# Reordering VectorE and ScalarE work in the state-space stage of a twelve-stage model kernel

### Which function is being tuned?

```python
def rms_norm(x, w):
    y = xf * lax.rsqrt(jnp.mean(xf * xf, axis=-1, keepdims=True) + NORM_EPS)
    return (y * w.astype(jnp.float32)).astype(x.dtype)

def ssd_mixer(z, xbc, dt_raw, conv_w, conv_b, dt_bias, a_log, d_skip, norm_w):
    ...
    xbc = jax.nn.silu(causal_depthwise_conv(xbc, conv_w, conv_b))      # conv width 4
    xs, bm, cm = jnp.split(xbc, [D_SSM, D_SSM + G * N], axis=-1)
    ...
    y_diag = jnp.einsum('bclsg,bclsgk,bcsgkp->bclgkp', cb, decay, xdt)
    states = jnp.einsum('bcsgn,bcsgk,bcsgkp->bcgkpn', bm, to_end, xdt)
    def step(h, inp):                                                  # over 4 chunks of 128 tokens
        s_c, d_c = inp
        return h * d_c[..., None, None] + s_c, h
    ...
    y_off = jnp.einsum('bclgn,bcgkpn,bclgk->bclgkp', cm, prev, jnp.exp(a_cum))
    y = y_diag + y_off + xs * d_skip.reshape(G, K)[:, :, None]
    y = y.reshape(bsz, seqlen, D_SSM) * jax.nn.silu(z)
```

### What was edited?

It makes three moves in the state-space stage. In the loop over the pairs, VectorE's `states(u)` is issued between the scaling of the x product of the next pair and its convolution `conv(u + 5, ...)`, where it was issued behind the convolution. ScalarE issues the first `z_silu(0)` ahead of the loop, before `conv_begun(5, ...)`. At the start, ScalarE writes `h_hi` (a Copy with a scale, as in its `norm` of the other stages) ahead of each square, where VectorE wrote it with a tensor_scalar; VectorE keeps `h_lo`, through `gained_lo`.

```diff
@@ ScalarE, ssd
                 for k in range(KD):
                     act.wait_ge(s_x[k], 16)
+                    if k == 0:
+                        act.wait_ge(s_par, 16)
+                    act.activation(h_hi[:, k, :], x[:, k, :], ACT.Copy, scale=param("norm_l1", k)).then_inc(s_hh, 1)
                     act.activation(norm_sq[:, k, :], x[:, k, :], ACT.Square).then_inc(s_sq, 1)
...
-                act.wait_ge(s_par, 16)
                 act.dma_start(par[:, first_params:], param_in[:, first_params:]).then_inc(s_gen, 16)
...
                 exps(0)
+                z_silu(0)
                 for u in range(7):
                     if u:
                         y_out(u - 1)
                     conv_begun(u + 5, 1, u + 1)
-                    if u == 0:
-                        z_silu(0)
@@ VectorE, ssd
+                dve.wait_ge(s_par, 16)
                 for k in range(KD):
                     dve.wait_ge(s_x[k], 16)
-                    if k == 0:
-                        dve.wait_ge(s_par, 16)
-                    gain = param("norm_l1", k)
-                    dve.tensor_scalar(h_hi[:, k, :], x[:, k, :], gain, None, ALU.mult).then_inc(s_hh, 1)
-                    settled().scalar_tensor_tensor(h_lo[:, k, :], x[:, k, :], gain, h_hi[:, k, :].bitcast(F32),
-                                                   ALU.mult, ALU.subtract).then_inc(s_h, 1)
+                    gained_lo("ssd", k)
...
                     if u < 7:
                         dve.wait_ge(s_px, u + 2)
                         scaled(1).then_inc(s_cs, 1)
+                    states(u)
+                    if u < 7:
                         conv(u + 5, 1, u + 1)
-                    states(u)
                     gated(u)
```

### Where does the old version spend its time?

One profiled execution on the slowest core, in us unless ns is written; L12 is line 12 of the kernel. 1 busy time (PEld: TensorE's weight loads), 2 busy tenths in 40 slices (PEclk: granted clock), 3 DMA queues, 4 the chain that ended last, 5 costly groups with the idle time before them and its releaser, 6 DMA issues.

```text
span 2951.8 us, 36496 instructions
## 1 busy us (share of the span) xinstructions
PE 2900.4 (98%) x13688; PEld 2339.6 (79%) x13688; DVE 1284.5 (44%) x1476; ACT 554.6 (19%) x784; POOL 1855.2 (63%) x1822
## 2 busy tenths in 40 slices
PE   8999999999989999999999999999999999999998
PEld 6778887888866777888888888888888777788887
DVE  6755445414455554423443314444244455443241
ACT  4450321000123442000111101210001444310000
POOL 5457548777752236767785566577777453577775
PEclk9999999999998999999999999999999999999999
DMA  4112212232220011222232222222322111122222
GB/s 151 58 58 86 72 58 100 86 106 100 78 83 32 23 43 65 92 92 100 91 122 74 83 100 72 72 100 86 106 95 90 68 57 57 58 100 87 105 91 87
DMA packets 38582, 242.35 MB, mean 82 GB/s; under 512 B 4288, under 2 KB 4672, under 8 KB 16608
## 3 DMA queue, kind: packets, MB, share of 16 engines
q1 hardware_dynamic: 37296, 237.19, 22.9%
q10 hardware_dynamic: 1200, 3.96, 0.4%
HBM read 239.04 MB, written 2.10 MB: 82 GB/s over the span
## 4 chain that ended last, share of the span: by engine, by line
PE 93%; DVE 3%; POOL 1%; ACT 1%; DVEq 1%; issue 1%; DMA 0%; ACTq 0%; POOLq 0%; SPq 0%
PE ps L400 65%; PE ps L427 12%; PE ps L1358 1%; PE ps L1327 1%; PE ps L1142 1%; PE ps L1159 1%; PE ps L1169 1%; PE ps L1285 1%; POOL w_lo L690 1%; PE ps L1344 1%; PE ps L1371 1%; PE ps L1275 1%; POOL w_hi L702 1%; PE ps L1130 0%; PE ps L1317 0%
## 5 line engine op out<-in xcount | busy, mean ns | idle before, releaser
L702 POOL CAST w_hi<-raw 128x512 fp32r<-128x512 f32 (+1 forms) x909 | 670.4, 753 | 1079.2 <-PE ps L400 861.3
L690 POOL TENSOR_TENSOR w_lo<-raw,w_hi 128x512 fp32r<-128x512 f32 (+1 forms) x909 | 1232.7, 1367 | 0.1
L400 PE MATMUL ps<-h_hi,w_hi 128*128 128x512 f32 x1904 | 753.8, 396 | 12.0 <-DVE h_lo L1823 9.2
L400 PE MATMUL ps<-h_hi,w_lo 128*128 128x512 f32 x1904 | 742.0, 390 | 0.0
L400 PE MATMUL ps<-h_lo,w_hi 128*128 128x512 f32 x1904 | 741.6, 389 | 0.0
L400 PEld LDWEIGHTS ps<-h_hi,w_hi 128*128 128x128 f32 x1904 | 357.8, 188 | 92.4 <-DVE h_lo L1823 10.0
L400 PEld LDWEIGHTS ps<-h_lo,w_hi 128*128 128x128 f32 x1904 | 358.0, 188 | 76.1 <-issue 4.1
L400 PEld LDWEIGHTS ps<-h_hi,w_lo 128*128 128x128 f32 x1904 | 357.7, 188 | 75.4
L400 PE MATMUL ps<-a_hi,w_hi 128*128 128x512 f32 x816 | 319.4, 391 | 3.9 <-DVE a_lo L1823 1.7
L400 PE MATMUL ps<-a_hi,w_lo 128*128 128x512 f32 x816 | 318.2, 390 | 0.0
L400 PE MATMUL ps<-a_lo,w_hi 128*128 128x512 f32 x816 | 318.0, 390 | 0.0
(11 more groups left out here) (294 smaller groups left out, 3618.0 us busy)
## 6 DMA issues: line engine op xcount, KB each, us to landing
raw<-weights SPq DMA_DIRECT2D x169, 1024.0 KB, 4.8
raw<-weights SPq DMA_DIRECT2D x64, 704.0 KB, 4.0
raw<-weights SPq DMA_DIRECT2D x8, 640.0 KB, 3.8
raw<-weights SPq DMA_DIRECT2D x8, 512.0 KB, 3.6
x<-x_in SPq DMA_DIRECT2D x8, 256.0 KB, 6.3
x_out<-x SPq DMA_DIRECT2D x1, 2048.0 KB, 6.3
scr<-phase_ret ACTq DMA_DIRECT2D x1, 1536.0 KB, 8.1
scr<-phase_mla ACTq DMA_DIRECT2D x1, 640.0 KB, 6.4
```

Of the source, the lines that this page charges most:

```text
L400: mm = pe.matmul(out_ap, a, b, start=(i == 0 and not begun), stop=(i == n - 1 and ended))
L690: pool.tensor_tensor(w_lo[:, slot, parts[j]], raw[:, slot, parts[j]], w_hi[:, slot, parts[j]].bitcast(F32), ALU.subtract).then_inc(s_split ...
L702: pool.tensor_copy(w_hi[:, slot, piece], raw[:, slot, piece]).then_inc(s_hi[j], 1)
```

### What were the times without the change?

| | |
|---|---|
| median of 3 executions | 2953.51 us (2953.43 to 2954.74) |
| the profiled execution | 2953.73 us, span 2951.8 us |
| PE (TensorE) busy | 2900.4 us, 98% of the span |
| DVE (VectorE) busy | 1284.5 us, 44% |
| ACT (ScalarE) busy | 554.6 us, 19% |
| POOL (GpSimd) busy | 1855.2 us, 63% |
| chain that ended last | PE 93%; DVE 3%; POOL 1%; ACT 1%; DVEq 1% |

### What was predicted before the run?

The prediction took TensorE, busy for 98% of the span, to set the time, so only ending its waits counts. Gains of 7.5 + 1.8 + 3.5 = 12.8 us gave 2940.7 us, with a range of 2937 to 2946 us.

### What happened to the run time?

Change in run time: -0.34%.

The changed kernel took 2944.42 us (median of 6, 2939.87 to 2946.17) against 2953.53 us for the kernel before (2953.43 to 2955.2). The ratio is 0.9966, with a 95% interval of 0.9955 to 0.9977. That is 9.1 us less; 12.8 us had been forecast, and 2944.42 us lies inside the range of 2937 to 2946 us. The profiled execution took 2946.17 us. The six times stand in two groups, three from 2939.87 to 2942.79 us and three from 2946.05 to 2946.17 us, and the median falls in the gap between them. So the interval is wide: it runs from 6.8 to 13.3 us less. The experiments and the traces have to tell what each move gave.

A forecast was written before the change was run, and what follows sets the result against it.

The forecast's parts named there:

- TensorE waits for the carried states in the pairs, and the move ends all of that, 7.5 us.: In the pairs, before L909: states come some 3.3 us sooner, ending the whole wait; 7.5 us, midway between 6.3 and 8.6.
- The later convolution has slack.: In the pairs on VectorE: the convolution comes later by 1.3 us or less, and the next turned x has slack for that.
- Silu of z ahead of the loop saves 1.8 us in pair 0.: In pair 0: TensorE waits 1.8 us for silu of z to free bank 0; issuing it after the exponentials saves that.
- ScalarE writing the upper part of x saves 3.5 us at the start.: At the start: `h_lo` is done near 17.3 us, while TensorE starts its last small product at 20.81 us; gives 3.5 us.
- Everything behind the stage shifts with it.: Behind the state-space stage: all work is TensorE's and shifts with the gains, 12.8 us in sum.

### Why was the prediction right in direction and 3.7 us too large?

**The measured gain, 9.1 us, is the two waits that TensorE lost in the state-space pairs.** Moving the carried states ahead of the next convolution, alone, took the kernel from 2953.39 to 2945.87 us, 7.5 us. With the first silu of z moved as well, and the old start, it took 2944.12 us, another 1.8 us. The whole change took 2944.42 us. The traces say the same: TensorE's first product behind the pairs starts at 199.61 us in the kernel before, at 192.04 us with the states moved, at 190.08 us with the silu moved too, and at 190.51 us in the whole change.

- *TensorE waits for the carried states in the pairs, and the move ends all of that, 7.5 us.* Right. The forecast took the middle of two readings of the wait, 6.3 us by matmuls and 8.6 us by weight loads, and the run with this move alone gave 7.5 us. In its trace no wait for the states is left, and the pairs are about 7.7 us shorter. The forecast gave no reason for the middle, so that the size fits this well is in part luck.
- *The later convolution has slack.* Right. In pair 2 it begins 1.45 us behind the scaling of its input, and 0.87 us behind it before, so it moved by 0.6 us and not by the states' 1.3 us. TensorE waits for nothing that follows from it in the pairs.
- *Silu of z ahead of the loop saves 1.8 us in pair 0.* Right. The silu now runs at 63.16 us, not at 70.12 us, and TensorE's wait of 1.8 us is gone. The difference of the two medians, 1.8 us, is small beside the 5 us by which single runs differ, so the traces carry this term: the first product behind the pairs comes 1.96 us earlier with it.
- *ScalarE writing the upper part of x saves 3.5 us at the start.* Wrong; this step failed, and it accounts for the miss. The start alone took 2952.99 us against 2953.20 us (ratio 0.9998, 0.9989 to 1.0007, so at most 3.2 us less), and putting the old start back in the changed kernel gave 2944.12 us against 2944.42 us. The forecast was right about the two other engines: the last lower part of x is done at 17.05 us. It then put TensorE's last small products right behind them and never priced TensorE itself, which needs 1.55 us for a tile, 0.86 us for the sum of squares and 0.69 us for three small products. That chain starts with the first square, and in the changed profile it ends where VectorE's used to end: the large products behind it begin at 21.61 us against 21.53 us before. The wait to be had was 1.33 us ahead of the last tile, and it stood in the very line of the timeline that gave the forecast its 20.81 us. That line is the first of the three small products of the last tile, and not TensorE's last one, which starts at 21.31 us.

  In this pair of profiles the wait was given back: the first square came 0.67 us later, and the clock rose to 2.4 GHz later too (the product of squares of the second tile took 1.91 us against 1.14 us), so the last product of squares started 1.59 us later, and the time from there to the large products was 1.51 us shorter. The first of these two is the change's doing. The second is not: two kernels with the old start had a late rise as well (1.91 us). With the old start, which VectorE ends, the large products began at 21.53, 21.55 and 21.66 us, whether the clock rose early or late; with the new one, which TensorE ends, at 20.78 us where it rose early (1.19 us) and at 21.40 and 21.61 us where it rose late. So in these profiles the new start gave between nothing and 0.75 us. With seven of the eight products of squares left out, the large products began 3.3 us earlier than in the changed kernel, and the kernel took 2940.42 us.
- *Everything behind the stage shifts with it.* Right as far as the medians tell: the gains of the two moves, 7.5 and 1.8 us, add up to 9.3 us, and the whole change gave 9.1 us. That they agree so closely is in part chance, since the six times of the changed kernel stand in two groups about the median and their interval runs from 6.8 to 13.3 us; alone it would not even exclude the 12.8 us that were forecast. In the one profiled pair of executions 9.1 us of lead became 7.5 us behind the four products of 16 rows that follow the pairs, where the clock stayed at 1.2 GHz for longer (a mean granted clock of 0.54 in the stretch from 195 to 200 us, against 0.78 from 205 to 210 us before). Such stretches differ in length from profile to profile; that they make the runs of one kernel differ by 3 to 9 us fits the profiles, but was not shown run by run.

The Trainium skill's page "TensorE: Matmul & The Clock Gate" (Part 1: The HAM clock gate) says that the point at which the clock rises varies from run to run with the state that the kernel's start happens to meet. The traces agree: with the same new start the product of squares of the second tile took 1.19 us in one profile, 1.87 us in another and 1.91 us in a third, and the large products began at 20.78, 21.40 and 21.61 us.

The Trainium skill's page "SBUF — State Buffer" (Who interferes with whom) says that VectorE and GpSimd share one pair of ports, and that a `tensor_scalar` of VectorE in a mode that uses both ports and an instruction of GpSimd shut each other out for a whole instruction. The trace agrees for the operation that was taken off VectorE, which is such a `tensor_scalar`: its 128x512 product with the channel weight took 0.48 us for tiles 1 to 3 (counted from 0), where GpSimd was idle, and about 1.5 us for tiles 5 to 7, beside GpSimd's split of the weights; for tiles 5 and 6 it ended 0.29 us after an instruction of that split (14.22 against 13.93 us, 16.65 against 16.36 us). So VectorE ended last at the old start; relieving it was real, and bought no more than the 0.75 us above.

### What carries over to other kernels?

A gain is bounded by the idle time of the bound engine in front of the instruction, not by how much earlier its operand can be ready: here TensorE showed 1.33 us of idle time, 3.5 us were forecast, and 0 to 0.75 us came. Before crediting a faster producer, add up the consumer's own work for the same items from its first one, and ask whether the new order delays that first one. Where an engine waits in nearly every turn of a loop for one short result, issue what makes it ahead of longer work that nobody waits for yet; that was worth the sum of the waits.

### What did the runs show of the hardware that was not expected?

The kernel before looked steady in its first three runs (2953.43 to 2954.74 us), but over 19 of its later runs it went from 2946.93 to 2955.57 us, in clusters near 2951.8, 2953.4 and 2955.0 us. The profiles show TensorE's clock at 1.2 GHz for a while at mostly the same few places (behind the 16-row products near 200 us, near 450 us, between 850 and 900 us, and at the end), with a length that differs from profile to profile: between 875 and 900 us the mean granted clock was 0.59 in the kernel before and 0.96 in the run with full rows in place of the 16-row products. A difference under 2 us could not be read from so few runs, and was read from the traces. That the stretches of slow clock make the clusters was not shown.

The 128x512 product of squares, in float32, took TensorE 0.86 us at 2.4 GHz (from start to start 1.55 us for a tile, less 0.23 us for each of three small products), more than the three small products together (0.69 us), whose operands are of the rounded type (fp32r). One small product took 0.63 us at 1.2 GHz and 0.39 us at 2.4 GHz in the timeline.
